# VectorE's side work allotted anew: conformer taps and the end of a top-k search in a two-layer hybrid decoder step

**Profiler page.** How to read it: one execution, slowest core, us unless ns; L and a number is a source line. 1 busy time by engine, 2 the same in 40 slices (tenths; PEclk the granted TensorE clock), 3 DMA queues, 4 the chain that set the end, 5 groups by cost and what they waited for, 6 DMA issues and landing times.

```text
span 3339.6 us, 49261 instructions
## 1 busy us (share of the span) xinstructions
PE 3109.4 (93%) x19038; PEld 2634.8 (79%) x19038; DVE 1859.8 (56%) x3019; ACT 1209.1 (36%) x2310; POOL 664.2 (20%) x669
## 2 busy tenths in 40 slices
PE   7899988898899999999989999888899999999997
PEld 4465676558899999999955657665698999999996
DVE  6589784436754433535465997643466543534346
ACT  4366715433521221212143665344424221222223
POOL 0000000120143333334200000002203333333331
PEclk9899989889999999999999999898899999999999
DMA  4211135162011111111131112342601111111111
GB/s 148 57 38 32 53 93 153 47 181 77 18 34 53 37 54 48 36 54 35 51 78 48 38 36 58 121 136 76 188 7 32 39 48 48 36 57 36 57 32 70
DMA packets 170516, 212.20 MB, mean 64 GB/s; under 512 B 61921, under 2 KB 136994, under 8 KB 169122
## 3 DMA queue, kind: packets, MB, share of 16 engines
q1 hardware_dynamic: 157602, 200.57, 20.1%
q10 hardware_dynamic: 12672, 8.39, 0.9%
HBM read 189.33 MB, written 13.08 MB: 61 GB/s over the span
## 4 chain that ended last, share of the span: by engine, by line
PE 66%; DVE 14%; issue 8%; ACT 6%; SPq 2%; DMA 1%; POOL 1%; ACTq 0%; DVEq 0%; POOLq 0%
PE PS L834 47%; DVE MIX L1811 3%; PE PS L847 2%; PE PS L815 2%; ACT X L1467 2%; DVE WORK L2018 2%; PE PS L1016 2%; ACT WORK L1614 1%; PE PS L1183 1%; PE PS L983 1%; PE PS L874 1%; SPq L449 1%; PE PS L1194 1%; PE PS L1028 1%; ACT WORK_parts L1465 1%
## 5 line engine op out<-in xcount | busy, mean ns | idle before, releaser
L834 PE MATMUL PS<-WORK_parts,WHIGH_parts 128*128 128x352 f32 x3936 | 811.2, 327 | 19.6 <-DVE MIX_parts L2367 10.5
L834 PEld LDWEIGHTS PS<-WORK_parts,WHIGH_parts 128*128 128x128 f32 x3936 | 672.8, 190 | 23.3 <-issue 23.3
L834 PE MATMUL PS<-WORK_parts,RING_parts 128*128 128x352 f32 x3024 | 657.8, 326 | 0.0
L815 PE MATMUL PS<-X,RING 128*128 128x352 f32 x1824 | 549.1, 464 | 17.8 <-ACT WORK L1420 9.0
L834 PEld LDWEIGHTS PS<-WORK_parts,RING_parts 128*128 128x128 f32 x3024 | 521.8, 189 | 0.0
L815 PEld LDWEIGHTS PS<-X,RING 128*128 128x128 f32 x1824 | 349.1, 192 | 216.6 <-issue 26.2
L1420 ACT ACTIVATE WORK<-PS 128x32 f32<-128x32 f32 (+7 forms) x456 | 193.2, 481 | 769.3 <-PE PS L834 566.7
L521 POOL TENSOR_TENSOR RING_parts<-RING,WHIGH_parts 128x1024 fp32r<-128x1024 f32 (+2 forms) x184 | 373.8, 2032 | 427.6 <-ACT WHIGH_parts L1420 424.0
L834 PE MATMUL PS<-X_parts,WHIGH_parts 128*128 128x352 f32 x2016 | 436.7, 325 | 0.0
L1811 DVE SCALAR_TENSOR_TENSOR WORK<-WORK,VEC 128x1072 f32<-128x1072 f32 x176 | 389.5, 2213 | 6.3
L1807 DVE TENSOR_SCALAR WORK<-WORK,VEC 128x1072 f32<-128x1072 f32 x88 | 68.8, 781 | 517.1 <-ACT WORK L1420 517.1
(11 more groups left out here) (345 smaller groups left out, 3777.9 us busy)
## 6 DMA issues: line engine op xcount, KB each, us to landing
RING<-w_up SPq DMA_DIRECT2D x88, 512.0 KB, 3.5
RING<-cache_k SPq DMA_DIRECT2D x256, 128.0 KB, 2.1
RING<-cache_v SPq DMA_DIRECT2D x200, 128.0 KB, 2.7
RING<-w_in SPq DMA_DIRECT2D x46, 512.0 KB, 3.6
RING<-w_down SPq DMA_DIRECT2D x80, 256.0 KB, 2.7
RING<-cache_v ACTq DMA_DIRECT2D x56, 128.0 KB, 3.1
RING<-cache_kidx SPq DMA_DIRECT2D x192, 32.0 KB, 1.8
WORK<-w_out SPq DMA_DIRECT2D x12, 512.0 KB, 6.3
```

Of the source, the lines that this page charges most:

```text
L815: mm = pe.matmul(thirds(n)[:, third, :], stationary(k), third_of(moving(k), third), start=k == 0, stop=k == k_tiles - 1)
L834: mm = pe.matmul(thirds(n)[:, third, :], a, x[:, third * THIRD:(third + 1) * THIRD], start=k == 0 and part == 0, stop=k == tiles - 1 and p ...
```

**Starting point.**

| What | Before |
|---|---|
| median of 3 runs | 3342.76 us |
| profiled execution, and its span | 3341.42 us, 3339.6 us |
| PE, DVE, ACT busy | 93%, 56%, 36% of the span |
| 190 to 300 us (GLU to XBC jobs): PE, DVE busy | 110.00 of 110.00 us, 104.50 us |
| 300 to 413 us (Z and K jobs): PE, DVE busy | 105.01 of 113.00 us, 94.29 us |
| 413 to 476 us (Q and V jobs): PE, DVE busy | 52.24 of 63.00 us, 58.65 us |
| first instruction of the width-4 convolution in two XBC jobs in a row, DVE | 238.27 us and 255.79 us |
| a 1024-wide tie step (L2107 to L2114) in the first chunk, DVE | 479.69 to 486.13 us |
| all 14 tie steps (L2107, L2108, L2109, L2111, L2114), DVE | 8.0 + 22.1 + 13.0 + 13.0 + 7.2 us |

**Task.**

```python
u = x @ params['w_in'][l]
z, xbc, dt_raw, q, k, v, qi, ki, wi, glu = jnp.split(u, points, axis=-1)
xbc, ssd_conv_new = causal_dwconv(xbc, ssd_conv_prev, w4, b4)        # width 4
y_ssd, ssm_new = ssd_scan(xs, dt, a, bm, cm, ssm_prev)               # chunks of 128 tokens
y_att = attend(q, k, v, qi, ki, wi)                                  # index_select: lax.top_k(score, 256)
gl = glu[..., :CC_WIDTH] * jax.nn.sigmoid(glu[..., CC_WIDTH:])
c, cc_conv_new = causal_dwconv(gl, cc_conv_prev, w31, b31)           # conformer, width 31
x = layer_norm(ALPHA * x + jnp.concatenate([y_ssd, y_att, y_cc], -1) @ w_out, ...)
# then a gated feed-forward network with a causal convolution of width 3
```

**Patch.** The five instructions of a tie step now yield one by one, with an estimate for each. Projection jobs: the 2 us of `aside` in each of the six XBC jobs are gone, as are the 9 us ahead of the first V job; the 6 us behind that job are 4. What an aside gets after the K, Q and Q jobs (5, 8 and 8 us) stays. Chunks: instead of 2 us behind the weighting of a chunk's input and 4 us at its end, 5 us are given just ahead of the wait for `y`.

```diff
                         step.then_wait(dve.tensor_scalar(tie, x, CUT[:, j:j + 1], None, ALU.is_equal))
+                        yield w / 1500
                         step.then_wait(dve.tensor_tensor_scan(so_far, tie, tie, 0.0, ALU.add, ALU.max))
+                        yield 2 * w / 960
                         step.then_wait(dve.scalar_tensor_tensor(out=so_far, in0=so_far, scalar=NEED[:, j:j + 1], in1=tie,
                                                                 op0=ALU.is_le, op1=ALU.mult))
+                        yield w / 960
                         step.then_wait(dve.scalar_tensor_tensor(out=x, in0=x, scalar=CUT[:, j:j + 1], in1=so_far,
                                                                 op0=ALU.is_gt, op1=ALU.add))
-
+                        yield w / 960
                         step.then_wait(dve.tensor_scalar(x, x, 1.0, -BIG, ALU.subtract, ALU.mult))
-                        yield 6 * w / 960
+                        yield w / 1500
...
                 for n in range(N_IDX, N_A):
-                    if JOBS[n] == ("in", T_V):
-                        spend(9, aside)
                     project(n)
...
-                        spend(2 if j < T_GATE else 0 if j <= T_K else 5 if j < T_Q else 8 if j < T_V else 6 if j == T_V else 0, aside)
+                        spend({T_K + 1: 5, T_Q: 8, T_Q + 1: 8, T_V: 4}.get(j, 0), aside)
...
                                       ).then_inc(ssd["taken"], 1)
-                    spend(2, aside)
                     dve.wait_ge(ssd["scores"], ch + 1)
...
                     if not last:
                         if ch == 0:
                             dve.wait_ge(pool_step, 3)
+                        spend(5, aside)
                     dve.wait_ge(ssd["y"], ch + 1)
...
                     gated = step.mark(dve.tensor_tensor(y, y, YT[:, :, 0:L], ALU.mult))
-                    if not last:
-                        spend(4, aside)
-                    else:
+                    if last:
```

**Effect.** Faster: a run takes 1.2% less time than it did.

The kernel after takes 3301.5 us (median of 4 runs, 3290.1 to 3306.32) against 3341.93 us before; the ratio is 0.9876, with a 95% interval of 0.9849 to 0.9903. The profiled execution has a span of 3301.2 us against 3339.6 us.

The account below looks back on a forecast made before the run. TensorE was taken to set the projection's pace at 14.2 us a job, standing still when VectorE lags over one job. 2 layers x (7.4 + 8.5) = 32 us, less 2 us, gave 3313 us, range 3303 to 3328.

Parts of the forecast that it names:

- The lag stays under a job and the three waits, 7.4 us, go: Projection: with XBC jobs at 14.9 us of VectorE, TensorE's waits of 3.94, 1.29 and 2.21 us vanish.
- The end wait shrinks from 10.76 by 8.5 us: Projection's end: with ties moved into the chunks, VectorE finishes soon after the last V job, leaving some 2.3 us.
- the sum, 2 layers x (7.4 + 8.5): Both layers' projections: waits among the jobs plus the shortening of the end wait, 32 us gained.
- the 2 us taken off for overruns: Whole kernel: 2 us deducted from the 32 us gain for residual waits and overruns.
- The moved ties fit just inside the wait for y: Chunks: about 20 us of ties fall into four chunks, up to 6.2 us each, inside VectorE's 6.37 us wait.

**Why the prediction was wrong, and what held.**

The kernel went from 3341.93 to 3301.5 us; 3313 us, range 3303 to 3328, had been forecast. The direction was right, and so was the mechanism, TensorE's waits for VectorE; what they cost was put too low, and the gain of 40 us was taken for 30.

**The main cause of the gain** is that TensorE no longer waits for VectorE's backlog in the input projection. VectorE did the search, the width-4 convolution, the conformer's taps and the ties there, and fell more than a job behind. With less for it to do ahead of the stage's end the projection went from 311.46 to 290.76 us in each of the two layers: 41.4 us, against a gain of 40.4 us in the time and of 38.4 us in the profiled span.

**"The lag stays under a job and the three waits, 7.4 us, go"**: they went, with a small one of 0.54 us that the sum had left out. 864 matmuls now run without a wait between them. The margin was smaller than forecast, though: VectorE took 15.9 us for an XBC job and not 14.9, since before the change these jobs lay up to 18.7 us apart and not 17.5 throughout. Four of them took 65.0 us where four of TensorE's take 56.9, so the lag grew by 8.1 us in them; one job is 14.2 us.

**"The end wait shrinks from 10.76 by 8.5 us"**: by 8.66 us, to 2.10 us.

**The step that failed is the sum, 2 layers x (7.4 + 8.5).** It took a wait of TensorE to cost its own length, and put the slower matmuls behind it at nothing. The matmuls of the projection took 292.71 us before and 288.61 us after, 4.1 us a layer or 8.2 us in all. Before the change the granted clock fell from 1.00 to 0.50 behind two of the waits (2.4 to 1.2 GHz; 5 matmuls in 2 us instead of 8): the job behind the wait of 3.94 us took 16.13 us, where a job behind a wait took 14.44 us at the full clock, and the five jobs behind the wait of 2.21 us took 72.93 us instead of 71.2. Together the lower clock cost 3.3 us a layer. The other 0.8 us are 0.2 us for each of the four jobs that began behind a wait, 14.44 instead of 14.23 us. The timeline of before had shown it: the job of 16.13 us stood beside jobs of 14.44 us. The Trainium skill, in "TensorE: Matmul & The Clock Gate", section "What's actually happening", describes TensorE's throttled clock as the default state and activity as what releases it; the trace agrees in kind, with 0.50 behind two of the waits and 1.00 through the 864 matmuls without one. With 8.2 us for the slower matmuls, 1.1 us for the two small waits and the 2 us taken off for overruns, of which 0.6 came, 3313 becomes about 3302 us.

**Is the lower clock due to the waits?** Partly settled. In four kernels without a wait among the jobs the matmuls of the projection took 288.6 us: the kernel after, the kernel before with only the taps taken out of the XBC jobs, and the kernel after with its ties at the old places of the chunks or in whole steps. With the taps put back the waits and the 292.71 us came back. A wait made by four additional passes of ScalarE ahead of taking out a K job left the clock at 1.00 (3.48 us of wait, then a job of 14.44 us). With further waits made ahead of it, at the Z jobs, the same wait of 3.48 us lowered it (a job of 15.95 us), while VectorE and the DMA engines did the same as the other time: VectorE 2.07 us of work in the wait and none behind it, the DMA share 0.00 and then 0.49. A wait of 2.21 us lowered the clock and one of 3.28 us did not. So among these jobs the clock fell only behind waits, and neither VectorE's load nor the memory's picks the wait; what does stays open.

**The gains are not separate.** The prediction added the two waits as independent terms. For the whole change that was harmless, as both went; for parts it would have been wrong. With only the taps taken out of the XBC jobs the kernel took 3335.63 us: the waits among the jobs and the lower clock went (12.1 us a layer), but the wait at the end grew from 10.76 to 18.09 us. With the taps put back, and the rest of the change kept, it took 3320.63 us: the end wait was 2.10 us, and the waits among the jobs were there. The projection gained 4.7 us by the one, 8.6 us by the other, and 20.7 us by both.

**"The moved ties fit just inside the wait for y"**: nearly, at a price of 0.2 us in the first layer's chunks and 0.4 in the second's. VectorE had 19.4 us more to do there, about the 20 us forecast, but the sizes of the single portions were off. The pieces given for 5 us took 6.94 us in the first chunk (466.57 to 473.51 us) and 6.9 us in the second, more than the 6.2 forecast and than the wait of 6.37 us; in the second chunk TensorE's next product for `y` still came on time, 14.0 us behind the last, as VectorE had slack ahead of it too. They were long since the estimates behind the yields count only elements. A tie instruction took 0.62 us at 384 elements and 1.28 us at 1024: a slope of 0.66 us for 640 elements, and 0.22 us that don't depend on them. The Trainium skill, in "VectorE: DVE Perf Modes", section "The TRN2 errata — SBUF-src ops pay a fixed extra latency per instruction", gives (N + 151) / 0.96 ns for an fp32 tensor-tensor add. An estimate by it for the tie instruction, which is another one (a scalar-tensor-tensor), is 0.56 and 1.22 us, and the trace lies 0.06 us above it at both.

**What the place and the size of the pieces are worth.** With the same pieces at the two old places of the chunk the kernel took 3331.5 us, 30 us more than after, 26.3 us of them in the chunks. Ahead of the weighting that TensorE's product needs there are 3.5 us of slack and 1.35 us in which VectorE waited for ScalarE, behind it 6.4 us, and in the second chunk 8.9 us were put ahead of it: TensorE waited 3.83 us. This is the second main finding: most of what the projection gained would have been lost again had the ties simply moved. The prediction never asked what the old places would have cost. With whole tie steps at the new place the kernel took 3298.31 us, within the spread of after. That does not show that cutting the steps up is worth nothing: in the first layer TensorE waited 2.48 us for VectorE behind two whole steps, and ahead of them the start of the chunks took 5.8 us less because the granted clock there was 1.00 and not 0.58; in the second layer, at an equal clock, whole steps cost 1.2 us.

**What to carry to other kernels.**

Where a helper engine's side work is spread over a stage, look at its backlog as one account: taking work off early only helps if the stage's end can take it, and the same microseconds can show as several waits. Side work belongs behind the last thing that the bounding engine needs from the helper and ahead of the helper's own wait; measure the slack at each place by the time from the helper's result to its use. When waits of TensorE are to go, compare the length of equal jobs too: a job behind a wait can carry a share of its cost. And where two kernels come out equal, compare the granted clock of the parts before calling a change worthless: a part at another clock can hide what it costs.

**What the runs showed of the hardware.**

In the projection the granted clock fell to 0.50 behind waits of 3.94, 2.21 and 3.48 us, and made the job behind the wait 1.4 to 1.7 us longer than the 14.44 us of a job behind a wait at the full clock; it stayed at 1.00 behind waits of 3.48, 3.28, 1.29 and 1.21 us. There both layers of a kernel agreed (16.13 and 16.13 us; 15.95 and 15.85; 14.44 and 14.44), and so did two kernels with the same order of waits. The wait's length alone doesn't decide it.

The clock also fell at the projection's end, in the kernel after too. Behind its wait of 2.10 us the stretch up to the first product for `y` ran at 0.58 and took 20.11 us in both layers. With whole tie steps the waits there were 2.55 and 2.57 us, and the layers did not agree: 14.34 us at 1.00 in the first, 20.05 us at 0.57 in the second. These 5.8 us are more than the 4.1 us a layer that the matmuls of the projection gained, and the profiled execution of the kernel after still pays them.

Stretches that no kernel changed, from the chunks' end to the next layer's projection, took 1181.7 to 1189.1 us in different executions. Differences of 5 us in a whole kernel are read better from the stretch that was changed.
